# Decoder trunk: where the state-space tiles, the mixer projections and the output projection stand among the attention units

### What is the reference?

```python
for l in range(DEPTH):
    h = _rmsnorm(res, norm_mix_g[l])
    z = h @ w_in[l]                       # 1024 x 2564
    u, dq, dk, dv, fq, fk, fv, fg = jnp.split(z, offs, axis=-1)
    ssm_out = _s5(u, ...)                 # complex diagonal scan over time, then GELU and GLU
    diff_out = _diff_attention(...)       # 4 heads, softmax(q1 k1) - lam * softmax(q2 k2)
    fox_out = _forgetting_attention(...)  # 4 heads, softmax with summed log forget gates
    mixed = jnp.concatenate([ssm_out, diff_out, fox_out], axis=-1)
    res = res + mixed @ w_out[l]          # 1024 x 1024
    h = _rmsnorm(res, norm_ffn_g[l])
    res = res + (_swiglu(h, ...) if l % 2 == 0 else _moe(h, ...))
return _rmsnorm(res, final_norm_g)[:, N_META:]
```

### What was edited?

In both layers only the projections of u and of the differential queries and keys now stand ahead of attention. Attention becomes 23 steps: nine d units, a gap of three steps, nine f units, two steps more. The eight state-space tiles stand one in each of the first steps on TensorE, VectorE and GpSimd, and the projections dv, fv, fg and fqk in steps 0 to 9. The GELU comes in step 10, the GLU in step 12. In steps 13 to 20 the first two pieces of the output projection are begun, features 0 to 5 of 8, in banks 6 and 7, which are kept open; features 6 and 7 follow when attention has ended. To make room, the score buffers move to the fifth slot of the weight ring, so weights go through four slots, and the columns of w_in come in another order.

The diff, cut to its core (left out: the semaphores of the ring, which now wait for the last matmul group of a slot; the place of two pieces in the tokens' output projection and of two copies on ScalarE):

```diff
-        s_buf = [cut(attn, 0, 2, L), cut(attn, 544, 2, L), cut(region["sinT"], 1088, 2, L)]
-        e_buf = [cut(attn, 1088, 2, L), cut(attn, 1632, 2, L), cut(region["sinT"], 544, 2, L)]
-        a_buf = cut(attn, 2176, 2, L)
-        aT_tail = cut(late, 7744, 2, 3, 64)
-        aT = cut(late, 5024, 2, 2, 2 * P)
+        s_buf, e_buf = ([cut(ring, 4 * SLOT + 544 * (3 * j + i), 2, L) for i in range(3)] for j in range(2))
+        a_buf = cut(ring, 4 * SLOT + 544 * 6, 2, L)
+        aT, aT_tail = cut(attn, 816, 2, 2, 2 * P), cut(attn, 1840, 2, 3, 64)
         o_buf_t, sq_o_t, rs_t = sb("o_buf", 2 * L), sb("o_square", 2 * L), sb("rstd", L)
-        t_dve2, t_pool2 = cut(late, 7744, L), sq_o_t[:, 0:L]
+        t_dve2, t_pool2 = cut(late, 7744, L), cut(attn, 2224, L)
...
-        groups = {}
+        groups, kept = {}, {}
 
 
         def open_group(pe, name):
-            n = len(groups)
+            n = len(groups) - len(kept)
             groups[name] = (n % 6, n // 6)
             if n >= 6:
                 pe.wait_ge(bank_free[n % 6], n // 6)
             return bank[n % 6]
 
+        def open_kept_group(pe, name, b):
+
+            groups[name] = kept[name] = (b, sum(g[0] == b for g in kept.values()))
+            return bank[b]
...
-        SLOTS = [0, 1, 2, 3, 4, 0, 1, 2] * DEPTH
+        SLOTS = [0, 1, 2, 3, 0, 3, 1, 2] * DEPTH
...
-            for name, lo, hi in (("u", 0, 256), ("fvg", 2304, 2564), ("dq", 256, 768), ("dk", 768, 1280),
-                                 ("dv", 1280, 1792), ("fqk", 1792, 2304)):
+            for name, lo, hi in (("u", 0, 256), ("dq", 256, 768), ("dk", 768, 1280), ("dv", 1280, 1792),
+                                 ("fvg", 2304, 2564), ("fqk", 1792, 2304)):
...
-        EARLY = (15, 13)
+        GAP = 3
+        STEPS = len(UNITS) + GAP + 2
+        FILLERS = {0: ("dv0",), 1: ("dv1",), 2: ("dv2",), 3: ("fv0",), 4: ("fv1",), 5: ("fv2",), 6: ("fg0",),
+                   7: ("fqk0",), 8: ("fqk1",), 9: ("fqk2", "fqk3")}
+        FORGET_AT = 7
+        OUT_EARLY = [{13: ((0, 2), (0, 3)), 14: ((0, 4), (0, 5)), 15: ((1, 2), (1, 3)), 16: ((1, 4), (1, 5)),
+                      17: ((0, 0),), 18: ((0, 1),), 19: ((1, 0),), 20: ((1, 1),)},
+                     {13: ((0, 2), (0, 3)), 14: ((0, 4), (0, 5)), 15: ((1, 2), (1, 3)), 16: ((1, 4), (1, 5)),
+                      17: ((0, 0),), 18: ((0, 1),), 19: ((1, 0),), 20: ((1, 1),)}]
+        GELU_AT = (10, 10)
         POOL_PHASES = 6
+
+        def at(s):
+
+            if 0 <= s < KIND_UNITS:
+                return s
+            if KIND_UNITS + GAP <= s < len(UNITS) + GAP:
+                return s - GAP
+            return None
+
+        def heads_last_at(s):
+            return at(s) is not None and heads_last(at(s))
...
-        GLU_AT = 2
-        SSM_AT = [{6: 0, 7: 1, 8: 2, 9: 3, 10: 4, 11: 5, 12: 6, 13: 7},
-                  {0: 0, 1: 1, 3: 2, 4: 3, 6: 4, 7: 5, 9: 6, 10: 7}]
...
+            def features(l, n, cname, i, rhs_ready=False):
+                w = chunk_ready(pe, f"{cname}{l}")
+                lo, m = (256, FH) if cname == "fvg" else (P * i, P)
+                key = "fg" if cname == "fvg" else cname
+                project(n, f"z{l}{key}{i}", w, lo, m, rhs_ready)
+                last_group[where[f"{cname}{l}"]] = f"z{l}{key}{i}"
+
+            def tokens(l, cname, key, cols, t):
+                w = chunk_ready(pe, f"{cname}{l}")
+                q0, qn = TT[t]
+                name = f"z{l}{key}{t}"
+                b = open_group(pe, name)
+                for k in range(KD):
+                    ins = mm(b[0:qn, 0:cols], hT[:, k, q0:q0 + qn], w[:, k, 0:cols], k == 0, k == KD - 1)
+                close_group(ins, name)
+                last_group[where[f"{cname}{l}"]] = name
+
+            def tile_of_states(l, i):
+                if i < NST:
+                    ssm_in(l, i)
+                if i >= 2:
+                    ssm_out(l, i - 2)
+
             def mixer_inputs(l, n):
-                steps = []
-
-                def feature(cname, key, cols, last):
-                    def f(key=key, cols=cols, last=last):
-                        w = chunk_ready(pe, f"{cname}{l}")
-                        ins = project(n, f"z{l}{key}", w, cols[0], cols[1], False)
-                        if last:
-                            pe.wait_ge(bank_full[groups[f"z{l}{key}"][0]], groups[f"z{l}{key}"][1] + 1)
-                            pe.sem_inc(chunk_used, 1)
-                    steps.append(f)
-
-                def tokens(cname, key, cols, t, last):
-                    def f():
-                        w = chunk_ready(pe, f"{cname}{l}")
-                        q0, qn = TT[t]
-                        name = f"z{l}{key}{t}"
-                        b = open_group(pe, name)
-                        for k in range(KD):
-                            ins = mm(b[0:qn, 0:cols], hT[:, k, q0:q0 + qn], w[:, k, 0:cols], k == 0, k == KD - 1)
-                        close_group(ins, name)
-                        if last:
-                            pe.wait_ge(bank_full[groups[name][0]], groups[name][1] + 1)
-                            pe.sem_inc(chunk_used, 1)
-                    steps.append(f)
-
-                w = chunk_ready(pe, f"u{l}")
                 for m in range(2):
-                    ins = project(n, f"z{l}u{m}", w, P * m, P, m == 0)
-                name = f"z{l}u1"
-                pe.wait_ge(bank_full[groups[name][0]], groups[name][1] + 1)
-                pe.sem_inc(chunk_used, 1)
-                for t in range(3):
-                    tokens("fvg", "fv", 256, t, False)
-                feature("fvg", "fg", (256, FH), True)
-                for cname in ("dq", "dk"):
-                    for h in range(DH):
-                        feature(cname, f"{cname}{h}", (P * h, P), h == DH - 1)
-                for t in range(3):
-                    tokens("dv", "dv", 512, t, t == 2)
-                for i in range(4):
-                    feature("fqk", f"fqk{i}", (P * i, P), i == 3)
-
-                def tile_of_states(i):
-                    if i == 0:
-                        ssm_weights(l)
-                    ssm_in(l, i)
-                    if i >= 2:
-                        ssm_out(l, i - 2)
-
-                for j in range(EARLY[l]):
-                    steps[j]()
-                    if j in SSM_AT[l]:
-                        tile_of_states(SSM_AT[l][j])
-                for i in range(len(SSM_AT[l]), NST):
-                    tile_of_states(i)
-                return steps[EARLY[l]:]
+                    features(l, n, "u", m, m == 0)
+                for j in range(2 * DH):
+                    features(l, n, ("dq", "dk")[j // DH], j % DH)
+                ssm_weights(l)
+                scores(l, 0)
+                scores(l, 1)
+                scores(l, 2)
+
+            def filler(l, n, key):
+                i = int(key[-1])
+                if key.startswith("dv"):
+                    tokens(l, "dv", "dv", 512, i)
+                elif key.startswith("fv"):
+                    tokens(l, "fvg", "fv", 256, i)
+                else:
+                    features(l, n, "fvg" if key == "fg0" else "fqk", i)
...
-            def attention(l, projections):
-                scores(l, 0)
-                scores(l, 1)
-                ssm_out(l, NST - 2)
-                ssm_out(l, NST - 1)
-                scores(l, 2)
-                for u in range(len(UNITS) + 2):
-                    if u < len(projections):
-                        projections[u]()
-                    if u + 3 < len(UNITS):
-                        scores(l, u + 3)
-                    if 1 <= u <= len(UNITS) and heads_last(u - 1):
-                        values(l, u - 1)
-                    if u >= 2 and heads_last(u - 2) and UNITS[u - 2][0] == "d":
-                        head_norm(l, u - 2)
-                    if u < len(UNITS):
-                        turn_probs(l, u)
-                    if u == GLU_AT:
+            def attention(l, n):
+                for s in range(STEPS):
+                    if s < NST + 2:
+                        tile_of_states(l, s)
+                    for key in FILLERS.get(s, ()):
+                        filler(l, n, key)
+                    if s >= 0 and at(s + 3) is not None:
+                        scores(l, at(s + 3))
+                    if heads_last_at(s - 1):
+                        values(l, at(s - 1))
+                    if heads_last_at(s - 2) and UNITS[at(s - 2)][0] == "d":
+                        head_norm(l, at(s - 2))
+                    if at(s) is not None:
+                        turn_probs(l, at(s))
+                    if s == GELU_AT[l] + 2:
                         glu(l)
+                    for i, k in OUT_EARLY[l].get(s, ()):
+                        output_early(l, i, k)
 
             def mix_ready(l, k):
 
-                if k == 0:
+                if k < 2:
                     pe.wait_ge(ev("ssm_out"), before_layer(l, "ssm_out") + 2)
```

(179 more changed lines are left out.)

10 lines of the change are left out of this document (3 added, 7 removed).

### Where does the old version spend its time?

One profiled execution on the slowest core, in us unless ns is written; L12 is line 12 of the kernel. 1 busy time (PEld: TensorE's weight loads), 2 busy tenths in 40 slices (PEclk: granted clock), 3 DMA queues, 4 the chain that ended last, 5 costly groups with the idle time before them and its releaser, 6 DMA issues.

```text
span 1603.8 us, 21755 instructions
## 1 busy us (share of the span) xinstructions
PE 1546.9 (96%) x7530; PEld 1249.7 (78%) x7530; DVE 1227.1 (77%) x1297; ACT 973.1 (61%) x1228; POOL 203.6 (13%) x244
## 2 busy tenths in 40 slices
PE   7999989999999988999999999999999999999997
PEld 5646779999865655888888888888888888888885
DVE  5878448645556643988988988888888888888897
ACT  1314333433311433888888888888888888888785
POOL 4455000120034401600000000000000000001100
PEclk9998799999999978999999999999999999999999
DMA  8401148954441105999999999999999999999993
GB/s 279 145 0 54 28 143 257 310 178 144 166 150 53 53 27 196 371 394 382 381 393 369 378 391 365 388 393 359 387 393 352 395 394 354 395 392 357 349 393 130
DMA packets 210602, 442.61 MB, mean 276 GB/s; under 512 B 13602, under 2 KB 40808, under 8 KB 210552
## 3 DMA queue, kind: packets, MB, share of 16 engines
q1 hardware_dynamic: 203832, 427.45, 73.6%
q0 software_dynamic: 3200, 11.56, 2.1%
q10 hardware_dynamic: 3520, 2.95, 0.7%
HBM read 426.17 MB, written 15.76 MB: 276 GB/s over the span
## 4 chain that ended last, share of the span: by engine, by line
PE 89%; DVE 5%; ACT 2%; DMA 1%; issue 1%; POOL 1%; DVEq 0%; ACTq 0%; POOLq 0%
PE bank L402 87%; PE bank L819 1%; DMA weight_ring<-in_moe_w 1%; PE bank L565 0%; PE bank L783 0%; DVE weights_lo L1834 0%; DMA late_region<-in_x 0%; PE bank L749 0%; DVE late_region L364 0%; DVE hT L1493 0%; DVE rstd L1484 0%; DVE cosT L365 0%; ACT late_region L1141 0%; ACT weights_hi L1141 0%; DVE rstd L1480 0%
## 5 line engine op out<-in xcount | busy, mean ns | idle before, releaser
L1834 DVE TENSOR_TENSOR weights_lo<-weight_ring,weights_hi 128x2048 fp32r<-128x2048 f32 x338 | 772.3, 2290 | 126.3 <-ACT weights_hi L1141 126.2
L1141 ACT ACTIVATE weights_hi<-weight_ring 128x1024 fp32r<-128x1024 f32 x676 | 712.2, 1061 | 162.1 <-PE bank L402 150.1
L402 PE MATMUL bank<-weights_hi,expert_hT_hi 128*128 128x512 f32 x896 | 353.9, 395 | 2.7 <-DVE expert_hT_lo L1897 2.1
L402 PE MATMUL bank<-weights_hi,expert_hT_lo 128*128 128x512 f32 x896 | 349.7, 390 | 0.0
L402 PE MATMUL bank<-weights_lo,expert_hT_hi 128*128 128x512 f32 x896 | 349.1, 390 | 0.0
L402 PEld LDWEIGHTS bank<-weights_hi,expert_hT_hi 128*128 128x128 f32 x896 | 168.4, 188 | 37.0 <-issue 2.3
L402 PEld LDWEIGHTS bank<-weights_hi,expert_hT_lo 128*128 128x128 f32 x896 | 168.1, 188 | 35.9
L402 PEld LDWEIGHTS bank<-weights_lo,expert_hT_hi 128*128 128x128 f32 x896 | 168.4, 188 | 33.5
L402 PE MATMUL bank<-weights_hi,expert_gT_hi 128*128 128x512 f32 x448 | 175.1, 391 | 0.0
L402 PE MATMUL bank<-weights_hi,expert_gT_lo 128*128 128x512 f32 x448 | 174.5, 389 | 0.0
L402 PE MATMUL bank<-weights_lo,expert_gT_hi 128*128 128x512 f32 x448 | 174.4, 389 | 0.0
(11 more groups left out here) (325 smaller groups left out, 1644.8 us busy)
## 6 DMA issues: line engine op xcount, KB each, us to landing
weight_ring<-in_moe_w SPq DMA_DIRECT2D x336, 1024.0 KB, 8.0
weight_ring<-in_dense_w SPq DMA_DIRECT2D x32, 1024.0 KB, 7.2
weight_ring<-in_w_in SPq DMA_DIRECT2D x8, 2048.0 KB, 13.1
weight_ring<-in_w_out SPq DMA_DIRECT2D x4, 2048.0 KB, 7.7
h_slots<-attn_temps SPq DMA_DIRECT2D x12, 514.0 KB, 9.9
attn_temps<-h_slots POOLq DMA_DIRECT2D x7, 514.0 KB, 7.4
y_slots<-hT POOLq DMA_DIRECT2D x7, 512.0 KB, 5.6
y_slots<-attn_temps SPq DMA_DIRECT2D x5, 512.0 KB, 10.4
```

Source lines behind the costliest of these rows:

```text
L402: return nc.tensor.matmul(o, lhsT, rhs, start=start, stop=stop)
L1141: return nc.scalar.activation(dst, src, ACT.Copy)
L1834: v.tensor_tensor(w_lo[:, m % SPLITS, :], mslot(m), w_hi[:, m % SPLITS, :].bitcast(F32), ALU.subtract).then_inc(ev("split_lo"), 1)
```

### What were the times without the change?

| | value |
|---|---|
| median of 3 runs | 1608.35 us (1607.38 to 1608.85) |
| the profiled execution, its own time | 1605.31 us |
| its span | 1603.8 us |
| layer 0, first `ssm_in` to the output projection | about 60 to 182 us |
| layer 0, output projection | 182 to 213 us |
| layer 1, input projections to the output projection | about 434 to 585 us |
| layer 1, output projection by tokens | 585 to 620 us |

### Did it help?

The kernel needs nearly the same time, 0.23% more.

The changed kernel took 1610.17 us (median of 20 runs, 1607.99 to 1612.84), the kernel before 1605.97 us (20 runs, 1603.24 to 1609.82). The ratio is 1.0023, with a 95% interval of 1.0016 to 1.0030: slower by some 4 us, where 14 us of gain were forecast and the range ended at 1608 us. The profiled execution has a span of 1610.4 us, 6.6 us more than the one before; the medians are 4.2 us apart, so what is read from these two traces overstates the difference by some 2 us.

What follows compares the result with a forecast made beforehand. It took TensorE's work to bound the mixers until attention, and the engine-to-engine chain to bound attention behind that. Gains 9 + 7 + 3 less 5 made 14 us: 1594 us, range 1581 to 1608 us.

Steps and rivals of the forecast that it cites:

- How much idle time there is: Behind attention, 140 to 182 us and 545 to 585 us: some 18 and 12 us that denser TensorE work could fill.
- Moving projections and tiles among the d units fills it (+16 us): Attention of both layers: moved projections and state-space tiles fill idle TensorE time, giving 9 us in layer 0, 7 in layer 1.
- The clock follows from filling the time: Attention: work moved among the d units should hold up TensorE's granted clock, 0.66 and 0.81 behind the mixers; no separate size.
- The early output counted as 3 us beyond the rest: Among the f units: 12 early output matmuls per layer fill the same idle time, so only 3 us beyond the 16.
- 5 us off for the d steps' order: d steps: GpSimd does scaling then turning, all engines in one order per step; 5 us taken off the gain.
- The forecast's own way to the other side: d steps become a chain 2.5 us longer than TensorE's work, 18 steps adding 45 us, about 1622 us; slower 0.12.
- VectorE idle during the first projections of layer 1: Layer 1's first ten projections: VectorE has little to do there; named among the points against, with no size of its own.

### Why was the prediction wrong?

The prediction was 1594 us with a range of 1581 to 1608 us; the kernel took 1610.17 us against 1605.97 us before. The main cause: the change is a gain and a larger loss. The output projection begun early among the f units (the early output) gives 12.7 us by itself (1593.61 against 1606.28 us with that part alone in the old order). The new order of projections, state-space tiles, GELU and gap loses more than that, 16 to 17 us (1610.17 against 1593.61 us, both with the early output); without the early output it took 1633.85 us, 28 us more than the kernel before. What TensorE loses in a stretch is counted below as its length less busy time times granted clock.

- **How much idle time there is: right.** The forecast read some 18 and 12 us of unused TensorE time from the end of attention in layers 0 and 1. Over the whole mixers TensorE lost 24.0 and 16.8 us before, and every variant has the same matmul work at full clock within 3 us in a layer, so it is mainly these losses that move the time.
- **Moving projections and tiles among the d units fills it (+16 us): this is the step that failed, in its sign.** In layer 1 of the changed kernel the d steps lost 12.9 us and the gap behind them 8.9 us, where the kernel before lost 4.1 us up to 545 us, when all but two projections are done, and 12.4 us in the rest of attention. A state-space tile isn't filler work. It brings TensorE little more than 2 us of matmuls and gives VectorE a scan of about 4 us (7 us where it also turns the tile) and GpSimd a turn of 4.5 to 6 us, on the same in-order engines that the attention units wait for. In step 5 TensorE stood 4.05 us for a head norm that VectorE reached only behind a scan and a turn; in step 8 it stood about 2 us for GpSimd's scaling behind a turn. With layer 1's tiles taken out of the d steps, TensorE lost 1.3 us there and not 12.9 us, which shows that the tiles cause that loss; they then cost 9.1 us at the end of the first projections, as eight projections don't cover eight tiles, and the time stayed at a ratio of 1.0020. In the old order 13 to 15 projections stand in that part.
- **The clock follows from filling the time: right as a mechanism, but it worked both ways.** From 140 to 182 us, in layer 0's attention, the granted clock rose from 0.66 to 0.84, and the stretch from 100 to 140 us fell from 1.00 to 0.87 behind the new waits. The Trainium skill, in "TensorE: Matmul & The Clock Gate", Part 1 (The HAM clock gate), says that the array's default is half rate and that activity releases it; the traces agree, with a granted clock of 0.50 among f units without the early output and 1.00 with it.
- **The early output counted as 3 us beyond the rest: mis-sized.** The forecast took it to fill the same idle time that the moved projections had already filled. It gives 12.7 us alone and 24 us in the new order. Its 24 instructions in each layer (0.242 us each in layer 0, an estimated 0.455 us in layer 1, 16.7 us in all) depend on nothing that the f units make, only on weights and on results that are already finished, and they stand two or four to a step. They therefore do what the tiles could not: the stretch of f units in layer 1 lost 0.6 us in 18.8 us.
- **5 us off for the d steps' order: mis-sized.** The sum went by totals (VectorE 91 us, GpSimd 51.5 us of a stretch of 122 us) and concluded that neither forbids the gain. Totals are true and don't decide; order does. With the early output in both, the new order costs 16 to 17 us. The forecast's own way to the other side, a chain of scan, turning and scaling in the d steps and 1622 us, was the right mechanism, at half the size: it had 2.5 us for each of 18 steps, 45 us in all, where the d steps lost some 12 us in each layer. That it is a chain was shown by taking one wait away: with the head norm put ahead of the scan, the 4.05 us vanished, other waits in the d steps grew by about as much, and the time rose to 1615.37 us, in part because the GLU then waited 6.9 us and not 3.84 us.
- **VectorE idle during the first projections of layer 1: named, and not priced.** It is busy 0 us from 440 to 470 us, where before it was busy 16.0 us. The work of about 97 us that it has in that layer is the same, so all of it comes later. The GELU, which needs the last tile, comes in the gap, where VectorE is the engine that everything waits for: its reciprocal of 3.55 us and what stands around it keep TensorE waiting 3.84 and 4.20 us. With the GLU two steps later, and the early output one, TensorE waited up to 6.8 us for the first f unit instead, and the kernel took 1619.73 us. In the old order the GELU ran beside the last projections.

That the gap of three steps is the cost was a further guess, and wasn't borne out: without the gap, and with the projections earlier, the kernel took 1622.98 us; what each of the two did apart isn't shown. By place, most of the 16 to 17 us lies ahead of the gap, as layer 1 shows: there the changed kernel lost 15.3 us up to its last projection and the old order with the early output 3.1 us, and behind that 9.5 against 6.5 us. What stays open is how they divide by cause between tiles in the d steps and the late GELU, since each variant that relieved one loaded the other.

### What carries over to other kernels?

Filler for an engine in a latency-bound part has to be work of that engine alone, with its operands long finished; a piece that also needs the engines on the chain lengthens the chain. Before moving such pieces, write down for one step the order on each in-order engine and look at which later item waits behind each moved one; totals per engine only say what is impossible. And when one change has several parts, price each by itself against the same idle time: here the part counted as a remainder, 3 us, was the only one that gave time.

### What did the runs show of the hardware?

How closely TensorE's work stands counts beside its amount. Taking away 24 early instructions per layer from among the f units (and issuing them behind) cost 24 us for an estimated 16.7 us of matmuls. In layer 1 TensorE's idle time from the gap to the end of the output projection rose by 3.1 us and the cost of the low clock by 6.8 us. In layer 0 the units from 180 to 190 us ran at a granted clock of 0.50 (1.2 GHz), although TensorE was still busy 8.51 of 10 us by the profile. In the kernel before, the same kind of stretch, 170 to 180 us, had 8.04 us at 0.53; with the early output alone it had 9.49 us at 1.00.
